# One stage for input projection, state-space recurrence and modulations, with the projection's row blocks handled in two halves

**Trace summary.** One profiled execution on the slowest core, in us unless ns is written; L12 is line 12 of the kernel. 1 busy time (PEld: TensorE's weight loads), 2 busy tenths in 40 slices (PEclk: granted clock), 3 DMA queues, 4 the chain that ended last, 5 costly groups with the idle time before them and its releaser, 6 DMA issues. The chain is left out here.

```text
span 1921.8 us, 21165 instructions; the slowest of 8 cores (1902.0 to 1921.8 us)
## 1 busy us (share of the span) xinstructions
PE 1632.0 (85%) x8369; PEld 1333.2 (69%) x8369; DVE 1040.2 (54%) x1441; ACT 546.2 (28%) x804; POOL 407.2 (21%) x530
## 2 busy tenths in 40 slices
PE   5999999999967877774799679899999675669997
PEld 5788888888855663114778568688888565559996
DVE  4610032221208815996565377689999546745554
ACT  4521101011003112003444245233333243244442
POOL 0111000000004734996100144211111144200000
PEclk9999999999988998986899879999999887779999
DMA  7741101110019984740343544212222293236552
GB/s 241 219 104 66 61 28 39 39 28 33 0 47 219 206 147 154 237 174 2 119 149 110 168 143 135 67 62 88 75 96 89 76 256 90 67 131 219 179 186 97
DMA packets 128523, 223.18 MB, mean 116 GB/s; under 512 B 27636, under 2 KB 73892, under 8 KB 127140
## 3 DMA queue, kind: packets, MB, share of 16 engines
q1 hardware_dynamic: 101608, 154.18, 27.5%
q0 software_dynamic: 15488, 52.96, 7.8%
q10 hardware_dynamic: 11328, 14.68, 3.3%
HBM read 177.25 MB, written 44.54 MB: 115 GB/s over the span
## 5 line engine op out<-in xcount | busy, mean ns | idle before, releaser
L113 PE MATMUL fc_ps<-fc_x_hi,fc_w_hi 128*128 128x512 f32 (+1 forms) x800 | 306.6, 383 | 2.5 <-DVE fc_x_lo L119 2.5
L113 PE MATMUL fc_ps<-fc_x_hi,fc_w_lo 128*128 128x512 f32 (+1 forms) x800 | 305.7, 382 | 0.0
L113 PE MATMUL fc_ps<-fc_x_lo,fc_w_hi 128*128 128x512 f32 (+1 forms) x800 | 305.7, 382 | 0.0
L1930 DVE SCALAR_TENSOR_TENSOR mc_acc<-mc_ps,mc_taps,mc_acc 128x488 f32<-128x488 f32 (+2 forms) x324 | 216.6, 669 | 16.5 <-DVEq L1935 6.9
L113 PE MATMUL mc_ps<-m_h_hi,mc_w_hi 128*128 128x512 f32 (+1 forms) x480 | 171.6, 358 | 11.8 <-DVE mc_w_lo L119 6.1
L113 PEld LDWEIGHTS fc_ps<-fc_x_hi,fc_w_hi 128*128 128x128 f32 x800 | 151.8, 190 | 31.5 <-issue 2.8
L113 PEld LDWEIGHTS fc_ps<-fc_x_hi,fc_w_lo 128*128 128x128 f32 x800 | 151.6, 189 | 28.9
L113 PEld LDWEIGHTS fc_ps<-fc_x_lo,fc_w_hi 128*128 128x128 f32 x800 | 151.8, 190 | 28.6
L113 PE MATMUL mc_ps<-m_h_lo,mc_w_hi 128*128 128x512 f32 (+1 forms) x480 | 170.6, 355 | 0.0
L113 PE MATMUL mc_ps<-m_h_hi,mc_w_lo 128*128 128x512 f32 (+1 forms) x480 | 170.5, 355 | 0.0
L119 DVE TENSOR_TENSOR fc_w_lo<-fc_wt,fc_w_hi 128x1024 fp32r<-128x1024 f32 x24 | 29.3, 1225 | 174.0 <-ACT fc_w_hi L316 173.9
(11 more groups left out here) (396 smaller groups left out, 3442.8 us busy)
## 6 DMA issues: line engine op xcount, KB each, us to landing
y_yt<-in_w_ada_dram SPq DMA_DIRECT2D x12, 2048.0 KB, 9.5
fc_wt<-in_w_mix_dram SPq DMA_DIRECT2D x24, 512.0 KB, 4.1
ff_wg<-in_w_gate_dram SPq DMA_DIRECT2D x22, 512.0 KB, 5.6
ff_wg<-in_w_up_dram SPq DMA_DIRECT2D x22, 512.0 KB, 6.4
ff_wd<-in_w_down_dram SPq DMA_DIRECT2D x22, 512.0 KB, 4.5
st_xc<-s_xbc SPq DMA_DIRECT2D x17, 640.0 KB, 9.6
m_x_rows<-in_w_mix_dram SPq DMA_DIRECT2D x20, 512.0 KB, 4.0
s_xbc<-mc_acc POOLq DMA_DIRECT2D x40, 256.0 KB, 2.3
```

The lines of the kernel that those rows point to most:

```text
L113: mm = nc.tensor.matmul(to, left[x], right[y], start=(first and p == 0), stop=(last and p == 2))
L1930: last = nc.vector.scalar_tensor_tensor(out=to[:, :, lo:hi], in0=of[:, :, lo + k - half:hi + k - half], scalar=taps[:, t, k:k + 1], in1=to ...
```

**Timings so far.**

| | us |
|---|---|
| median of 3 runs | 1924.67 (1924.22 to 1991.27) |
| the profiled execution, its own span (core 0) | 1921.8 |
| spans of the eight cores in it | 1902.0 to 1921.8 |
| PE busy | 1632.0 (85% of the span) |
| DVE busy | 1040.2 (54%) |
| ACT busy | 546.2 (28%) |
| POOL busy | 407.2 (21%) |

**Reference program.**

```python
xn = rmsnorm(h, norm_gain[l])
proj = jnp.einsum('bld,dc->blc', xn, w_in[l])        # (2048 x 1024) @ (1024 x 3072)
u_ssm, z_ssm, h_conv, b_conv, c_conv, z_conv = ...   # 512 columns each
# recurrence over the rows, complex state of 64 per group of 16 columns, 32 groups:
bu_re = jnp.einsum('blgh,gph->blgp', u32, bb_re)     # and bu_im
s = lax.associative_scan(_scan_combine, (a, bu), axis=1)
y_ssm = gelu(C s + d * u), gated, * silu(z_ssm)
v = c_conv * h_conv                                  # three taps along the rows, then * b_conv * silu(z_conv)
h = h + jnp.einsum('blc,cd->bld', concatenate([y_ssm, y_conv]), w_out[l])
# second block, before everything else:
mx = silu(c) @ w_ada[l] + b_ada[l]                   # (1024) @ (1024 x 6144)
mc = silu(c_ctx) @ w_ada[l] + b_ada[l]
```

**Patch.** The three stages become two. `first_columns_and_scan` takes the projection, the matrices of the recurrence, the states, the recurrence and the modulations; `conv_output` keeps the 16 row tiles of the output projection and the loads of `toeplitz` and `uc`.

In the new first stage the 16 U units come first. The other 80 units are ordered by halves: five groups of four weight tiles with row blocks 0 and 1, then the five groups backwards with blocks 2 and 3. `x_hi` and `x_lo` hold two blocks instead of four, so the columns of x of blocks 2 and 3 (which are normalised first, for U: `ORDER = (2, 3, 0, 1)`) are loaded, normalised and split again in eight pieces of 128 rows (`columns_back`, `norm_back`, `columns_back_hi`, `columns_back_lo`), and all weight tiles but those of the middle group are loaded and split twice: 40 tiles instead of 24. Work of the old second and third stage stands between units on TensorE: turning after 4 units, kernels after 4, states after 8 (reading `uc` in pieces, chunks reordered), and four modulation matmuls after every second unit 24 times, now with 32 output partitions each at partitions 0, 32, 64 and 96 of one bank. The recurrence runs on VectorE alone over all 16 state groups, one step per unit (three of the short ones), on contiguous views; the states are stored with the chunk's place in its block outermost, and `s5_outputs` reads them with a stride, in two instructions where it had one.

```diff
-    FIRST = SC
-    RING, WS, RAW, OUTS = 6, 4, 2, 4
+    ORDER = (2, 3, 0, 1)
+    GROUP, GROUPS = 4, 10
+    KEPT = GROUPS // 2 - 1
+    LATER = 2 * GROUP * GROUPS
+    FIRST = SC * LB
+    RING, WS, RAW, OUTS, ROWS, TURNED = 5, 4, 2, 4, 4, 4
+    weights_after = {max(b, i - SC - RAW): i for b, i in weights_after.items()} | {40: BEFORE_BACK, 41: BEFORE_BACK + 1}
+    back_after = {30: 0, 31: 1, 35: 2, 36: 3, 37: 4, 38: 5, 39: 6, 40: 7}
+    TURN_FROM, KERNELS_FROM, STATES_FROM = FIRST + 10, FIRST + 15, FIRST + 20
+    SCAN_FROM, SCAN_STOP, SCAN_ON = FIRST + 29, FIRST + 33, FIRST + 42
+    MOD_FROM = FIRST + 30
-        x_hi, x_lo = m.sb_r("x_hi", P, KD, L), m.sb_r("x_lo", P, KD, L)
+        x_hi, x_lo = m.sb_r("x_hi", P, 2, KD, NB), m.sb_r("x_lo", P, 2, KD, NB)
...
+            for b in range(LATER):
+                if b in weights_after:
+                    weights(weights_after[b])
+                if 20 <= b < 26:
+                    load_uc(b - 18)
+                if b in back_after:
+                    columns_back(back_after[b])
+                if b >= 30 and b % 2 == 0 and (b - 30) // 2 + 2 < MODS:
+                    load_ada((b - 30) // 2 + 2)
...
+                for g in range(AT_ONCE):
+                    mm = nc.tensor.matmul(psm[M_ * g:M_ * g + M_, :], both[:, k, :], ada[:, i % 2, g * NB:(g + 1) * NB],
+                                          start=(k == 0), stop=(k == KD - 1))
...
+            def times(o, x, a, width):
+                shape = (P, 2, QP, width)
+                x1, x2 = t1[:, :, :, 0:width], t2[:, :, :, 0:width]
+                nc.vector.tensor_tensor(x1, x, over(a[:, 0:1, :, None], shape), ALU.mult)
+                tt(x2, x, over(a[:, 1:2, :, None], shape), ALU.mult)
+                nc.vector.tensor_tensor(o[:, 0, :, :], x1[:, 0, :, :], x2[:, 1, :, :], ALU.subtract)
+                tt(o[:, 1, :, :], x1[:, 1, :, :], x2[:, 0, :, :], ALU.add)
+            def at_step(k):
+                return st[:, :, :, k * NSB:(k + 1) * NSB]
...
+def conv_output(nc, d, toeplitz, ident, kernel_rows, uc, uc_in):
+        pso = [m.ps(f"pso{i}", P, D) for i in range(3)]
+            for j in range(T8):
+                sp.wait_ge(projected, j + 1)
+                at = (T8 - 1 - j) * H1
+                sp.dma_start(toeplitz[j * H1:(j + 1) * H1, :, :], kernel_rows[:, :, at:at + P]).then_inc(t_loaded, 16)
+                sp.dma_start(uc[j * H1:(j + 1) * H1, :, :], uc_in[j, :, :].rearrange("(g h) c -> h g c", h=H1)).then_inc(uc_loaded, 16)
```

More of the change, by code:

```diff
@@ L158, in first_columns, with block_of, item_of @@
     CB = NB // T8
-    by_act = [items[i][0] not in (C, B) for i, n in units]
-    freed = [sum(x == by_act[s] for x in by_act[:s + 1]) for s in range(len(units))]
-    def outs_before(s):
-        return sum(items[i][0] in (U, GATE) for i, n in units[:s])
+    AGAIN = NB // P
+    BACK = 2 * AGAIN
+    BEFORE_BACK = SC + GROUP * (KEPT + 1)
+    ITEMS = SC + GROUP * (GROUPS - 1)
+    def block_of(b):
+        return 2 * (b // (LATER // 2)) + b % (2 * GROUP) // GROUP
+    def item_of(b):
+        g = b // (2 * GROUP)
+        return SC + GROUP * (g if g <= KEPT else g - 1) + b % GROUP
@@ new lines, in kind_of, with unit, raw_of @@
+    def kind_of(i):
+        if i < SC:
+            return U, i
+        g = (i - SC) // GROUP
+        group = g if g <= KEPT else GROUPS - 2 - g
+        return (GATE, i % GROUP) if group == GATES_AT else (PARTS[i % GROUP], group - (group > GATES_AT))
+    def unit(s):
+        return (s % SC, ORDER[s // SC]) if s < FIRST else (item_of(s - FIRST), block_of(s - FIRST))
+    def raw_of(i):
+        return i if i < BEFORE_BACK else i + BACK
+    last_use = {}
+    for s in range(FIRST + LATER):
+        last_use[unit(s)[0]] = s
@@ L268, in _ @@
+            spread_factors(0)
             for piece in range(PER):
-                for i in range(FIRST):
-                    if piece == PER - 1 and i % 2:
+                for i in range(SC):
+                    if piece == 0 and i == 2:
+                        spread_factors(1)
+                    if piece == PER - 1 and i % 2 == 0:
                         spread_factors(PER + i // 2)
@@ new lines, in _ @@
+            for p in range(2, PIECES, 2):
+                norm(p)
+                factors(p + 1)
+                norm(p + 1)
+                if p + 2 < PIECES:
+                    factors(p + 2)
+                rest(p)
+                rest(p + 1)
+                if p == 4:
+                    dve.wait_ge(act_done, 1)
+                    tt(s(X), are, s(DT), ALU.mult)
+                    dve.sem_inc(for_act, 1)
+                    angles()
+                    dve.sem_inc(for_act, 1)
@@ L1074, in inputs_hi @@
                     act.wait_ge(made, 2 * (n - 1))
-                nc.scalar.activation(s_hi[:, n % 2, :, :, :], states(n), ACT.Copy).then_inc(x_his, 1)
+                for ri in range(2):
+                    last = nc.scalar.activation(by_block(s_hi, n, ri), states(n, ri), ACT.Copy)
+                last.then_inc(x_his, 1)
             def ways_hi(t):
@@ L1113, in inputs_lo @@
                 dve.wait_ge(x_his, n + 1)
-                minus_hi(nc, s_lo[:, n % 2, :, :, :], states(n), s_hi[:, n % 2, :, :, :]).then_inc(x_los, 1)
+                for ri in range(2):
+                    last = minus_hi(nc, by_block(s_lo, n, ri), states(n, ri), by_block(s_hi, n, ri))
+                last.then_inc(x_los, 1)
             nc.vector.memset(q_hi[:, 0, :, :, :, :].bitcast(F32), 0.0).then_inc(zeros_hi, 1)
```

1128 lines of the change are left out of this document (628 added, 500 removed).

**Effect.** New time over old: 0.9645, so faster.

| | before | changed |
|---|---|---|
| median of 4 runs, us | 1924.45 (1920.65 to 1991.27) | 1856.26 (1849.53 to 1865.43) |
| ratio to before | | 0.9645, 95% interval 0.9605 to 0.9685 |
| span of the profiled execution, slowest core | 1921.8 | 1847.6 |
| the two or three stages up to `s5_outputs` | 884.0 | 810.5 |
| the row-tile stage alone | | 153.6 |

The account below looks back on a forecast made before the run. TensorE bounds the projection, loads of yc the second stage, the recurrence the third. 1921.8 - 315.5 + 145 + (4.2 + 11.5 + 14.1) + 51.2 + 8 + 3 - 5 + 1.5 = 1839.8 us span, 1843 with 2.9 added; range 1808 to 1876.

Parts of the forecast that it names:

- The two stages go, and work placed between units costs only TensorE's time: Old second and third stages: their 315.5 us go; in the merged stage TensorE is the bound, inserted matmuls cost their own time.
- Item 3: Insertions between units on TensorE: turning 4.2, kernels 11.5, states 14.1 us; nothing for the strided read of uc (doubling: +14).
- Item 4: Modulations between units: four matmuls take five record times, 2.13 us; 24 groups 51 us, bounds 20 and 82.
- rival A: Modulations: the four matmuls of a group run at once, 31 us less, 1812 us; chance 0.15.
- Item 5: Return to full-size matmuls after an insertion on TensorE: 40 at 0.2 us, 8 us.
- Item 6: Turn of the halves in the merged stage: TensorE waits 3 us (0 to 8) for the last piece of x.
- Item 7: Head: two factor matmuls come half a unit earlier and four buffers replace two, -5 us (0 to -10).
- Item 2: New conv_output: 19 us to tile 0's copy, 8 tiles 77, last 7 tiles 42, end 7; 145 us, bounds 130 and 171.
- rival C: conv_output is held by full DMA queues in all its tiles: 171 instead of 145 us, 1869 us; chance 0.13.
- Costed at nothing: Merged stage: 16 more weight tiles and the recurrence on VectorE (2.9 us a step) hide beside TensorE's units.
- Rival E: VectorE becomes the bound in the second half: at 7.5 us a step 1925 us, above it slower; chance 0.05.
- D: One SP queue carries x, weights and w_ada; each of 24 modulations waits 3 us, 72 us more, 1915 us; chance 0.06.

Follow-up runs that it names:

- e1: Changed kernel with the states' matmuls reading uc contiguously and ScalarE reordering in its copy; ratio to the kernel before 0.943, states 16.6 us against 33.0.
- e4: Changed kernel with modulation matmuls at two output places instead of four, modulations wrong; a group 2.05 us against 1.20, its one execution 1892.8 us.
- e3: Changed kernel with modulation groups standing two together behind every fourth unit; eight matmuls 2.06 us, ratio to the kernel before 0.951.
- e5: Changed kernel with the factor matmuls of piece 1 put back ahead of all units; ratio to the kernel before 0.966.
- e7: Changed kernel without the second stage's loads of toeplitz and uc, recurrence outputs wrong; row-tile stage 111.1 us against 153.0 on the mean of the cores.
- e12: Changed kernel with each wide recurrence step's two products made three times; last U copy to next stage 534.5 us against 527.7 on the mean of the cores.
- e2: Changed kernel with the factor matmuls of piece 1 put back ahead of all units, the same kernel as e5 in another session; profiled execution 1871.0 us.

**Why the prediction was right or wrong.**

- **The two stages go, and work placed between units costs only TensorE's time.** Right. Units stay at 5.44 us and clock 1.00, and from 335 us to the stage's last matmul TensorE is without work for 1.3 us.
- **Item 3, the states.** Wrong. The step was "I take nothing, since a float32 record takes in its columns at half the rate ... which leaves the reading side slack". e1 shows that the stride doubles the states' time (16.6 to 33.0 us), beyond the bound of +14 that was set from ScalarE's strided copy. The bound was right in kind and should have been the value taken: the nearest row for a strided read showed a slower read, and no row showed slack. The kernels were 2.0 us dearer, the turning 0.7 cheaper than their terms.
- **Item 4, the modulations.** Wrong in mechanism; rival A is what happens. The step was "a matmul's second record must follow its first, which holds back everything behind it". The rows of weight loads in pairs came from matmuls whose outputs alternate between only two halves, and with two places no more than two can run together. e4 restores that case and gets the pairs, 2.05 us. Four places run four. Measured 28.7 us, returns included, against 51.2 and 24 returns of 0.2. By that step e4's two places would have cost 2.13 us and a return of 0.34, 2.47 in all, and not 2.05.
- **Item 5, the returns.** The gap is there. With the modulations it is 0.34 us (from e3: 2.06 less 2 x 0.86), where the prediction took 0.2 from the earlier trace rows.
- **Item 6, the turn of the halves.** Right as to cause, since the wait is for `fc_x_lo`, in size 1.5 against 3 us.
- **Item 7, the head.** Wrong in sign: 4.4 us in the two profiled cores and 2.4 on the mean of eight, against -5. The step was "two of the factor matmuls come half a unit earlier"; the same edit moved the pair of piece 1 two half units later, and that pair is what normalisation, the split of the third weight tile and the next pieces stand behind. It accounts for 3.9 us (e5). The gain of 5 us from what came earlier and from four buffers was too high as well: with the pair put back, it is 1.4 us.
- **Item 2, the row-tile stage.** The mechanism was right (the pieces beside the first eight tiles are what slows them, e7), the size off. To the copy of tile 0 it is 16.3 us for 19, then 10.6 a tile for 9.6, so 85 for 77, and 6.6 for 6.0, so 39.6 for 36. From the copy of tile 14 on it is 12.6 for 13 (one tile of 6.0 and the 7 kept). Sum 153.6 for 145. The first eight tiles went towards rival C, the others did not.
- **Costed at nothing.** The 16 further weight tiles and the recurrence are hidden in the changed kernel, where TensorE's only idle time from 335 us to its last matmul is the 1.3 us at the turn. Rival E did not come about: even at 5.5 us a step the stage is 7 us longer (e12), and its 7.5 us a step were not tried. Nor did D: no wait for w_ada shows in the changed kernel.

The insertions, returns among them, came to 78.7 us for 89.0, with two misses of opposite sign: with their returns the states were put 17 us too low and the modulations 27 too high. That these came near to cancelling is luck. The difference of 7.8 us in the span (1847.6 - 1839.8) is 9.4 (head) + 8.6 (row tiles) + 3.8 (end of the stage and rest) - 10.3 (insertions) - 1.5 (turn) - 2.2 (behind), where 2.0 of the head's 9.4 come from which two cores were the slowest.

**What to carry to other kernels.**

Price small matmuls between large ones as rounds and not as counts: matmuls to separate groups of output partitions (four of 32 here) are one round together, those to the same partitions are a round each, and each return to full-size matmuls is paid once, so put groups together where buffers allow. A reordering is free on an engine that has time and dear on the bound one: the same stride cost 16 us as TensorE's moving operand and nothing in ScalarE's copy. When an order is read off a diff, follow each of the moved instructions in both directions; one pair that came earlier hid one that came later and cost 3.9 us.

**What the runs showed that was not expected.**

- A moving operand of 256 float32 elements with a step of 64 bytes: 0.258 us a record with returns, 0.130 contiguous (e1).
- The granted clock can be 0.81 on some cores and 1.00 on others in the same stretch of one execution: cores 2 to 5 in e5, all but 4 and 5 in e2.
- TensorE, busy 510 to 515 us of the 520 from 130 to 650 us on all eight cores, was granted 1.00 there in the changed kernel up to its last matmul, except for 3.4 us on two cores.
- Removing 6.3 MB of 29.5 MB, in pieces of 16 partitions, from a stage that TensorE fills to 67% took 27% off its length (153.0 to 111.1 us).
